# Two transformer blocks on one core: the order of weight splits, attention steps and one reduction is changed

### What is the reference?

```python
def first_block(x, c, ...):            # 2 layers
    for layer in range(2):
        shift, scale, gate = ada_modulation(c, ...)
        h = x * (1 + scale) + shift
        y = mixer_ab(h, ...) if layer == 0 else mixer_c(h, ...)
        x = layer_norm(ALPHA * x + gate * y)
        shift, scale, gate = ada_modulation(c, ...)
        y = square(relu((x * (1 + scale) + shift) @ w1)) @ w2     # 1024 -> 4096 -> 1024
        x = layer_norm(ALPHA * x + gate * y)
# mixer_ab: 8 heads of windowed attention with sinks ("window"), and
#           8 heads over the top 64 keys of an index score ("sparse")
# mixer_c:  16 heads of causal attention ("causal")

def second_block(x, p, ...):           # 2 layers
    for i in range(2):
        h = rms_norm(x)
        x = x + (mixer_a(h) if i == 0 else mixer_b(h))
        x = x + sigmoid(rms_norm(x) @ ple_w_gate) * (p @ ple_w_proj)
    return rms_norm(x)
# mixer_a: 16 heads, neighbourhood attention with a bias table, silu gate ("near")
# mixer_b: 16 query and 4 key heads, rms norm and axial rotation of q and k, silu gate ("full")
```

### What was edited?

The change moves items in the list and removes some `prepare` items; no product, weight tile or output differs.

- Window and sparse attention: `values(0)` comes before `scores(3)`; the `next_high` ahead of `scores(4)` becomes `prepare(1)`, and the later `prepare(1)` is gone.
- Causal attention: the transposes of pair 4 and the scores of pair 4 come behind the last projection tile and `values(3)`.
- Near attention: the first key tile's item comes before the rms norm; the two inner gate items get the default `ahead`; the gate multiplication of the first half (`gated`) comes before `scores(6)`; `prepare(1)` is gone.
- Full attention: the two items of the second gate half get the default `ahead` in place of 1 and 0; `prepare(1)` is gone; in `q_rope` the sums of squares come before the rotation.

```diff
--- before.py
+++ after.py
@@ -621,8 +621,8 @@
     scale(1)
     add("topk", first=8)
     ada_tiles(1)
+    values(0, (low,))
     scores(3, [], right, late=None)
-    values(0, (low,))
     probs(1)
     scale(2)
     add("rope", what=[(1280, 8, None, HD)], rows=rows(), after=evicted(bq))
@@ -635,7 +635,7 @@
     values(2)
     ada_tiles(1, 7)
     probs(3)
-    add("next_high", until=8)
+    prepare(1)
     ada_tiles(1)
     y = [opened(R["ab_w_out"][0], n * 512, 512, KD, "ht", ("y_ln", n, 0), (2 * n, 2 * n + 1)) for n in range(2)]
     scores(4, key_turned + bq_turned, left, late=None)
@@ -643,7 +643,6 @@
     o_last = values(3)
     ada_tiles(1)
     scale(4)
-    prepare(1)
     ada_tiles(1)
     scale(5)
     probs(4)
@@ -711,12 +710,12 @@
     scores(3, [turned[3]]), values(1), probs(2)
     qk_rows = roped(k1, D + 512)
     v[1](0)
-    turn_pair(4, (q1, k1), qk_rows)
     values(2), probs(3)
-    scores(4, [turned[4]])
     v1 = v[1](1)
     o_last = values(3)
+    turn_pair(4, (q1, k1), qk_rows)
     turn_pair(5, (q1, k1), qk_rows)
+    scores(4, [turned[4]])
     split_out(0, o_last)
     turn_pair(6, (q1, k1), qk_rows)
     scores(5, [turned[5]]), probs(4)
@@ -775,9 +774,9 @@
     scores, probs, values, scale = attention([("near", h // 2, h % 2, 8 + h // 2, 2048 + HD * h, h) for h in range(16)])
     pair[0] = 0
     q0 = halves(q[0], 4, False, False)
+    k[0](0, 2)
     tick("ssq", 4)
     norm_rms(0)
-    k[0](0, 2)
     q0 = add("evict", banks=q0["banks"], tile=q0["tile"], half=q0["half"], end=("tok", 0, (0, 0), 512), ends=(0, 1))
     k0 = k[0](1, 2)
     add("bias_table", rows=rows(), part=0)
@@ -806,15 +805,14 @@
     g[0](0)
     scores(5, [turned[5]]), probs(4)
     turn_pair(6, (q1, k1), bias_rows)
-    g[0](1, 1)
+    g[0](1)
+    first_gated = gated(0, 3 * D)
     scores(6, [turned[6]]), values(4, (v1,)), probs(5)
-    first_gated = gated(0, 3 * D)
     turn_pair(7, (q1, k1), bias_rows)
-    g[1](0, 0)
+    g[1](0)
 
     def after_near(y, split):
         scores(7, [turned[7]])
-        prepare(1)
         split(0)
         values(5), probs(6)
         g[1](1, 1)
@@ -863,15 +861,14 @@
     scores(0, key_turned + [turned[0]])
     add("q_scale", half=1)
     turn_two(2)
-    g[1](0, 1)
+    g[1](0)
     scores(1, []), probs(0)
-    g[1](1, 0)
+    g[1](1)
     scores(2, [turned[2]]), values(0, (kv,)), probs(1)
     turn_two(4)
     scores(3, [], (0, 1)), values(1), probs(2)
     turn_two(6)
     scores(4, [turned[4]]), values(2), probs(3)
-    prepare(1)
     scores(5, [], (0, 1))
     o_last = {0: values(3)}
     probs(4)
@@ -2212,14 +2209,14 @@
                     rope(it, lambda t: ax[:, 1, 0, t, :], lambda t: ax[:, 1, 1, t, :], 2, HD // 4)
 
                 elif kind == "q_rope":
-                    projected(it)
-                    rope(it, lambda t: ax[:, 0, 0, t, :], lambda t: ax[:, 0, 1, t, :], 2, HD // 4, range(1))
                     for t in range(T):
                         dve.wait_ge(squares_ready, T * it["half"] + t + 1)
                         link(nc.vector.tensor_reduce(q_sum[:, t, :], q_square[:, it["half"], t, :].rearrange("p (h d) -> p h d", h=8), AX, ALU.add))
                     nc.vector.tensor_scalar(small[:, 0, :], q_sum[:, :, :].rearrange("p t h -> p (t h)"), 1.0 / HD, RMS_EPS, ALU.mult, ALU.add)\
                         .then_inc(q_ready, 1)
                     dve.wait_ge(q_ready, it["half"] + 1)
+                    projected(it)
+                    rope(it, lambda t: ax[:, 0, 0, t, :], lambda t: ax[:, 0, 1, t, :], 2, HD // 4, range(1))
 
                 elif kind == "q_scale":
                     rsqrt(small[:, 0, :], T * 8)
```

### What does the profiler show before the change?

How to read it: one execution, slowest core, us unless ns; L and a number is a source line. 1 busy time by engine, 2 the same in 40 slices (tenths; PEclk the granted TensorE clock), 3 DMA queues, 4 the chain that set the end, 5 groups by cost and what they waited for, 6 DMA issues and landing times.

```text
span 1070.1 us, 14685 instructions
## 1 busy us (share of the span) xinstructions
PE 986.2 (92%) x5692; PEld 798.4 (75%) x5692; DVE 725.9 (68%) x1117; ACT 544.3 (51%) x869; POOL 61.3 (6%) x47
## 2 busy tenths in 40 slices
PE   6887998999999989999899999989997999978895
PEld 2663567989898766777798989867886887765684
DVE  3498578777785685757875545587545687885675
ACT  3357625636264244643564535345565565636662
POOL 0000004200000000000440100000000000210000
PEclk9998999999999889999999999999999999989898
DMA  9746477889987466323697865636333165640140
GB/s 351 254 156 256 168 242 240 279 308 323 315 306 269 171 207 235 124 79 117 219 303 223 235 190 195 197 113 195 126 119 118 51 210 183 196 138 20 31 157 40
DMA packets 106931, 204.85 MB, mean 191 GB/s; under 512 B 3488, under 2 KB 37680, under 8 KB 106864
## 3 DMA queue, kind: packets, MB, share of 16 engines
q1 hardware_dynamic: 103808, 193.25, 53.8%
q0 software_dynamic: 3056, 10.67, 3.5%
HBM read 202.76 MB, written 1.15 MB: 191 GB/s over the span
## 4 chain that ended last, share of the span: by engine, by line
PE 68%; DVE 17%; ACT 6%; DMA 4%; issue 4%; SPq 1%; ACTq 0%; DVEq 0%
PE bank L1688 13%; PE bank L1689 13%; PE bank L1690 13%; PE bank L1742 5%; PE bank L1743 5%; PE bank L1744 5%; DVE w_lo L1867 4%; PE bank L1763 2%; PE bank L1785 2%; ACT w_hi L1307 2%; DMA raw<-in_ab_w_in 1%; DMA raw<-in_ada_w 1%; PE bank L1588 1%; PE bank L1815 1%; ACT probs L1501 1%
## 5 line engine op out<-in xcount | busy, mean ns | idle before, releaser
L1867 DVE TENSOR_TENSOR w_lo<-raw,w_hi 128x2048 fp32r<-128x2048 f32 (+2 forms) x134 | 309.3, 2316 | 150.8 <-ACT w_hi L1307 149.7
L1307 ACT ACTIVATE w_hi<-raw 128x2048 fp32r<-128x2048 f32 (+2 forms) x134 | 248.6, 1857 | 138.9 <-PE bank L1690 73.5
L1688 PE MATMUL bank<-w_lo,ht_hi 128*128 128x512 f32 (+1 forms) x544 | 219.6, 404 | 11.4 <-DVE w_lo L1867 6.2
L1690 PE MATMUL bank<-w_hi,ht_lo 128*128 128x512 f32 (+1 forms) x528 | 207.4, 393 | 0.0
L1689 PE MATMUL bank<-w_hi,ht_hi 128*128 128x512 f32 (+1 forms) x528 | 207.4, 393 | 0.0
L1688 PEld LDWEIGHTS bank<-w_lo,ht_hi 128*128 128x128 f32 x544 | 104.7, 192 | 40.5 <-issue 19.5
L1742 PE MATMUL bank<-ht_hi,w_lo 128*128 128x256 f32 x448 | 127.4, 284 | 1.3 <-DVE w_lo L1867 1.3
L1743 PE MATMUL bank<-ht_lo,w_hi 128*128 128x256 f32 x448 | 126.8, 283 | 0.0
L1744 PE MATMUL bank<-ht_hi,w_hi 128*128 128x256 f32 x448 | 126.7, 283 | 0.0
L1690 PEld LDWEIGHTS bank<-w_hi,ht_lo 128*128 128x128 f32 x528 | 101.2, 192 | 21.6
L1689 PEld LDWEIGHTS bank<-w_hi,ht_hi 128*128 128x128 f32 x528 | 101.6, 193 | 19.1
(11 more groups left out here) (245 smaller groups left out, 1355.7 us busy)
## 6 DMA issues: line engine op xcount, KB each, us to landing
raw<-in_mlp_w SPq DMA_DIRECT2D x64, 1024.0 KB, 6.4
raw<-in_ada_w SPq DMA_DIRECT2D x44, 1024.0 KB, 5.2
raw<-in_a_w_in SPq DMA_DIRECT2D x16, 1024.0 KB, 5.3
raw<-in_c_w_in SPq DMA_DIRECT2D x12, 1024.0 KB, 5.4
raw<-in_b_w_in SPq DMA_DIRECT2D x10, 1024.0 KB, 5.0
raw<-in_ple_w_gate SPq DMA_DIRECT2D x8, 1024.0 KB, 5.0
raw<-in_ab_w_in SPq DMA_DIRECT2D x4, 1024.0 KB, 9.9
tok<-in_ada_w SPq DMA_DIRECT2D x4, 1024.0 KB, 12.8
```

Source lines behind the costliest of these rows:

```text
L1307: nc.scalar.activation(split_parts(n)[0], raw_tile(t), ACT.Copy).then_inc(high_done, 1)
L1688: nc.tensor.matmul(dst, a_hi[:, c, rows], lo[:, k, :], start=it["first"] and k == 0, stop=False)
L1690: mm = nc.tensor.matmul(dst, a_lo[:, c, rows], hi[:, k, :], start=False, stop=it["last"] and k == it["kc"] - 1)
L1867: nc.vector.tensor_tensor(lo, raw_tile(split[n]), hi.bitcast(F32), ALU.subtract).then_inc(low_done, 1)
```

### How fast was the old version?

| | |
|---|---|
| time, median of 3 runs | 1072.0 us (1069.66 to 1074.16) |
| profiled execution, its own time | 1072.0 us |
| its span | 1070.1 us |
| TensorE busy | 986.2 us (92%) |
| its weight loads | 798.4 us (75%) |
| VectorE busy | 725.9 us (68%) |
| ScalarE busy | 544.3 us (51%) |
| GpSimd busy | 61.3 us (6%) |
| mean granted TensorE clock | 0.97 of full |

### What was expected?

TensorE was taken to bound the kernel (986.2 of 1070.1 us busy), so only its idle stretches counted. The terms 8.7 + 1.5 - 2.4 - 1.8 gave 6.0 us less, 1066.0 us, with a range of 1058.5 to 1072.5 us.

### Did it help?

The kernel now needs 0.89% more time.

| | before | changed |
|---|---|---|
| time, median of 7 runs | 1073.33 us (1069.57 to 1076.11) | 1081.36 us (1077.99 to 1083.9) |
| ratio, 95% interval | 1 | 1.0089 (1.0067 to 1.0109) |
| profiled execution, its own time | 1072.0 us | 1075.2 us |
| its span | 1070.1 us | 1073.3 us |
| TensorE / VectorE / ScalarE busy | 986.2 / 725.9 / 544.3 us | 985.6 / 725.0 / 544.4 us |

The kernel is slower by 0.9%, where 0.6% less was forecast. The busy times stay: the same work waits elsewhere.

What follows compares the result with a forecast made beforehand.

Steps and rivals of the forecast that it cites:

- 2.4 us were forecast: Window and sparse (first) attention: a loss of 2.4 us, from a later fourth score pair and the earlier low split.
- the fourth score pair's softmax 1.4 us later: First attention: the fourth score pair starts behind the first values, delaying the chain to ScalarE's copy by 1.4 us.
- the early split, put at 1.0 us: First attention: the earlier low split adds about 1.0 us to the loss.
- 1.8 us were forecast: Causal attention: fifth and sixth score pairs come close together, no longer covered by the moved projection tile; 1.8 us new idle time.
- the slow clock that would go away: Full attention: moving the splits under the gate projections gives back about 3.1 us of slow clock.
- 8.7 us less were forecast: Full attention: about 3.5 us idle time, 3.1 slow clock, 0.8 for the second split, 1.3 at the stage's beginning.
- The 3.96 us wait: Full attention, sixth score pair: TensorE idles 3.96 us behind the prepare's split; about 3.5 us of idle time comes back.
- delay one transpose by 1.2 us that comes back: Full attention, query rotation: reductions set ahead delay one transpose about 1.2 us, regained because VectorE sets the pace there.
- 1.5 us less were forecast: Near attention, 6.15 us idle stretch: the prepare goes, but another split and the gate multiplication precede the maxima; 1.5 us gained.
- The way to the other side: Splits under the gate projections delay full and near softmax: 8.7 us shrinks to 1, 1.5 to nothing, losses stand; about 1075 us.

### Why was the prediction wrong?

**The outcome and its cause.** The changed kernel took 0.89% longer (1081.4 against 1073.3 us). Moves in three places cost about 14.8 us together, and the rest of the change gives back a third of that: with the three put back the kernel took 0.9951 of the time before, with all of the change 1.0089. The three are the rms norm behind the first key tile of the near attention (put back alone: 5.3 us less), the first values and the early low split in the window and sparse attention (4.5 us less), and the fifth score pair behind the projection tile in the causal attention (4.8 us less). Each of these carries about 3 us of uncertainty; the 14.8 us, measured in one kernel, carry about 4. In the traces the three stretches grew by 13.1 us, of which 6.5 are new idle time of TensorE; the other half is the same work at a lower clock.

**The step that failed: the start of the near attention had no term at all.** The prediction's sum had a gain in the full and in the near attention and a loss in the first and in the causal one, 6.0 us less in all; of the near attention it spoke of the inner items only. The moved rms norm looks free, since TensorE has two key tiles of work between the query tile and the next user of the query tile's banks. But the item that went ahead of it is a split, a pair of steps on two engines: ScalarE made its half (1.92 us) only behind the very squares of the norm, VectorE waited for it (3.62 us idle, where it had waited 1.67 us for the squares before) and took 2.29 us for its own, and the norm was ready 4.1 us later in the stage than before. TensorE waited 3.89 us for ScalarE's eviction (0.82 us there before), and the stretch became 4.2 us longer; with the norm back in its place it was 0.6 us longer than before, and the kernel took 5.3 us less.

**Two terms had the right mechanism and the wrong size.** For the window and sparse attention 2.4 us were forecast; the trace shows 5.1 us and the run with that stage put back 4.5. The forecast had the fourth score pair's softmax 1.4 us later; its maxima began 3.2 us later (100.58 against 97.40 us), as the values' own wait and a slow clock came on top; and the early split, put at 1.0 us, made its half of the stretch 2.6 us longer. TensorE's idle time in the whole stretch grew by 1.7 us only. For the causal attention 1.8 us were forecast; the new wait was 2.13 us, and the stretch grew by 3.8. What both forecasts lacked is the clock: behind or inside such a wait TensorE was granted 1.2 instead of 2.4 GHz. Six transposes took 1.39 us against 0.82, and from 100 to 105 us the granted clock was 0.50 against 0.57, over the two windows around it 0.59 and 0.55 against 1.00 and 0.75. The prediction counted the slow clock that would go away (3.1 us in the full attention) and none that would come.

The Trainium skill, "TensorE: Matmul & The Clock Gate", Part 1, gives this clock two levels for a kernel on one core, half and full, and nothing between them. The traces agree: every stretch that their clock records mark is at half, and windows with 0.59 or 0.66 are mixtures of the two.

**The full attention: right in direction, too large by 2.4 us or more.** 8.7 us less were forecast; the stretch became 6.3 us shorter in five of the six traces that have this part and 5.2 us in the other, and with this part alone the kernel took 1069.5 us, 0.38% less (0.18 to 0.58), which is 4.1 us. The 3.96 us wait behind the split that `prepare` ordered and the slow transposes behind it did go, as said. What was left out is the price of the second split at its new place: VectorE waited 3.79 us for the high part and took 2.29 us for the low one ahead of the gate and of the third pair's maxima, and TensorE waits 4.84 us there (0.73 before), with a slow clock behind it. The sums of squares ahead of the rotation were said to delay one transpose by 1.2 us that comes back. The transpose waited 2.33 us against 1.88 (0.45 us more), and by the traces the order gains: VectorE's rotation took less time outside GpSimd's (2.36 us became 0.75 for one pair of instructions), and the second score pair started 1.2 us earlier in all six traces. That order wasn't tried alone.

**The rest of the near attention: 1.5 us less were forecast, 0.4 us more came in the trace.** The wait for the banks fell from 6.15 to 4.74 us, as the prepare's split went and another tile's split took its place, and a new wait of 2.29 us for a copy on ScalarE, ahead of the score pair before it, took back what that gave. In the five traces with these moves the stretch is 0.2 to 1.4 us longer, in the three without them -0.5 to +0.9, so the sign isn't shown. What put the copy late wasn't tried.

**The way to the other side** that the prediction named, about 1075 us with the gains gone, was not what happened: the large gain came for the most part. The losses were more and larger. By the traces the five misses are 4.2 us for the start of the near attention, 2.7 for the window and sparse attention, 2.0 for the causal one, 2.4 for the full one and 1.9 for the rest of the near one, 13.2 us of the 14.0 between forecast (6.0 less) and measurement (8.0 more).

### What carries over to other kernels?

When an item moves ahead of another in an engine's order, write down what it waits for itself, not only how long it runs: a weight split holds VectorE for 2.29 us where its high part lies ready, and it put the norm back by 4.1 us where ScalarE had yet to make that part (1.92 us). Then follow every later item, short ones like a norm first, to the bank that TensorE needs next. Count the clock on both sides of the sum: in the causal attention a new wait of 2.13 us made the stretch 3.8 us longer, the rest of it slow clock, and over the three places where time was lost the clock took as much as the waits.

### What did the runs show of the hardware?

One trace of each kernel understates this change. The profiled executions differ by 3.2 us, the medians by 8.0. In the stretch from 130 to 456 us, where no item is moved, the changed kernel's trace is 4.1 us shorter than that of before, and other traces range from 5.1 us shorter to 3.7 us longer. The clock accounts for it: in that stretch TensorE was at half clock for 20.5 us in the trace of before and for 10.2 us in the changed one, and half of the difference is 5.1 us. Between 350 and 355 us, for one, TensorE was busy all the time in both kernels, but was granted full clock in one only. The windows, before and then changed (the changed kernel runs about 6 us later there, and its clock is 1.00 from 355 to 360 us too):

```profile
350.00:355.00 5.00, 5.00 (x17) 3.94 (x16) 1.35 (x2) 0.00 (x0) 0.00 (x0) 0.67 0.00 0
```

```profile
350.00:355.00 5.00, 5.00 (x40) 4.73 (x39) 3.04 (x6) 3.64 (x2) 0.00 (x0) 1.00 0.66 220
```

In the trace of before TensorE had been busy for 40 us without a gap of over 0.2 us when the clock fell, and four of the eight traces, of different kernels, have such a stretch there; why these and not the others wasn't tried. What follows for reading is that the length of the changed stage, taken between the same matmuls in both traces, agrees from run to run to 0.1 us in the causal attention (3.7, 3.7 and 3.8) and to about 1 us at the start of the near attention (4.2, 5.3 and 4.2), while the two spans don't.
